# Hybrid attention layer: the scores of both diff softmaxes in alternating row groups, the second value product in its own head

## The diff under test

Both diff score sets are issued together. For each block of 128 queries the first softmax uses rows 0 to 31 of the array and the second rows 32 to 63, in turns, and each block goes to another PSUM bank: blocks 3 to banks 0 and 1, blocks 0 and 2 together to banks 2 and 3, blocks 1 to banks 4 and 5. VectorE and ScalarE go through the eight blocks in the same order, 3, 0, 2, 1. The transposed probabilities of both attentions now use banks 0 to 3 instead of 4 to 7. A whole gate tile follows the scores, and the third one is cut in two halves, one before the first value product and one between the transposes of the mixture and its value product, which is now made in the same head. On VectorE, the output of the latent attention is taken after the second scan, followed by that of the diff attention.

```diff
     merged_ready=(0, 0, 0, 12, 0, 0),
     ln_var=(0, 0, 0, 0, 4, 0), ln_root=(0, 0, 0, 0, 4, 4), ln_ready=(0, 0, 0, 0, 4, 0),
 )
-HEAD_BANK = dict(q=4, kv=5, d01=6, oa=4, C=7, qT=5, d23=4, kT=6, gate0=7, dq=4, dk=5, a1t0=4, a1t1=5, a1t2=6, a1t3=7,
-                 gate1=4, pv1=5, gate2=6, a2t0=4, a2t1=5, a2t2=7, a2t3=6, pv2=7)
+HEAD_BANK = dict(q=4, kv=5, d01=6, oa=4, C=7, qT=5, d23=4, kT=6, gate0=7, dq=4, dk=5, s1t1=4, s2t1=5, gate1=6, gate2=4,
+                 pv1=5, pv2=7)
 HEAD_FIRST, HEAD_PROJ = ("q", "kv"), ("d01", "oa", "C", "qT", "d23", "kT")
-HEAD_REST = ("gate0", "dq", "dk", "a1t0", "a1t1", "a1t2", "a1t3", "gate1", "pv1", "gate2", "a2t0", "a2t1", "a2t2", "a2t3")
-HEAD_USE, HEAD_COUNT = {}, {b: 4 * HEADS for b in range(4)} | {b: 0 for b in range(4, 8)}
+HEAD_REST = ("gate0", "dq", "dk", "s1t1", "s2t1", "gate1", "gate2", "pv1", "pv2")
+LOW = dict(B=0, s0=1, s12=2, a1=3, a2=4)
+HEAD_USE, HEAD_COUNT = {}, {b: len(LOW) * HEADS for b in range(4)} | {b: 0 for b in range(4, 8)}
+DIFF_ORDER = ((1, 3), (2, 3), (1, 0), (2, 0), (1, 2), (2, 2), (1, 1), (2, 1))
 
 
 def place(name, h):
...
         if ph == phase:
             return v + step * RAISED[name][k]
         v += HEAD_COUNT[int(name[4])] if ph == "heads" and name[:4] in ("full", "free") else steps * RAISED[name][k]
+
+
+def score_at(n, t):
+
+    if n == 0:
+        return t, 0, t
+    return {3: n - 1, 0: n + 1, 2: n + 1, 1: 3 + n}[t], P if t == 2 else 0, 4 + DIFF_ORDER.index((n, t))
 
 
 class Chain:
...
 
                 for t in range(TT):
                     pe.wait_ge(raised[ready], at(ready, "heads", {"exp_ready": 12, "mix_ready": 4}[ready] * (h % 2) + t + 1, h // 2))
-                    b = claim_head(pe, f"a{a}t{t}", h)
+                    claim(pe, t, "heads", low(f"a{a}", t, h))
                     for kb in range(t + 1):
-                        mm = pe.transpose(psum[:, b, kb * P:(kb + 1) * P], causal_part(p, t, kb * P, (kb + 1) * P), ident)
-                    mm.then_inc(full[b], 1)
+                        mm = pe.transpose(psum[:, t, kb * P:(kb + 1) * P], causal_part(p, t, kb * P, (kb + 1) * P), ident)
+                    mm.then_inc(full[t], 1)
 
             def weigh_values(h, a, v):
 
                 b = claim_head(pe, f"pv{a}", h)
                 for t in range(TT):
-                    emptied_head(pe, f"a{a}t{t}", h)
+                    emptied(pe, t, "heads", low(f"a{a}", t, h))
                     for kb in range(t + 1):
                         mm = pe.matmul(psum[:, b, t * 64:(t + 1) * 64], causal_part(pT, t, kb * P, (kb + 1) * P), v(kb),
                                        start=(kb == 0), stop=(kb == t))
...
                 for i in range(2):
                     for j in range(2):
                         lane = slice(32 * (2 * hh + j), 32 * (2 * hh + j) + 32)
-                        claim(pe, 2 * i + j, "heads", 4 * h)
+                        claim(pe, 2 * i + j, "heads", low("B", 2 * i + j, h))
                         pe.matmul(psum[:, 2 * i + j, :], bT[lane, i, c, :], uT[lane, c, :],
                                   start=True, stop=True).then_inc(full[2 * i + j], 1)
-                if h > 0:
-                    weigh_values(h - 1, 2, diff_values)
                 pe.wait_ge(w_diff_in, 48 * (c + 1))
 
                 def diff_product(t):
...
                     if k1 == KD:
                         mm.then_inc(full[b], 1)
 
-                def scores(q, k, n):
-                    for t in range(TT):
-                        claim(pe, t, "heads", 4 * h + 1 + n)
-                        pe.matmul(psum[:, t, 0:(t + 1) * P], q[:, t * P:(t + 1) * P], k[:, 0:(t + 1) * P],
-                                  start=True, stop=True).then_inc(full[t], 1)
+                def score(q, k, n, t):
+
+                    b, col, _ = score_at(n, t)
+                    return pe.matmul(psum[:, b, col:col + (t + 1) * P], q[:, t * P:(t + 1) * P], k[:, 0:(t + 1) * P],
+                                     start=True, stop=True)
 
                 emptied_head(pe, "qT", h)
                 emptied_head(pe, "kT", h)
-                scores(qT[0:96, :], kT[0:96, :], 0)
+                for t in range(TT):
+                    claim(pe, t, "heads", low("s0", t, h))
+                    score(qT[0:96, :], kT[0:96, :], 0, t).then_inc(full[t], 1)
                 gate_tile(0, 0, 4)
                 pe.wait_ge(raised["diff_ready"], at("diff_ready", "heads", hh + 1, c))
                 turn_head("dq", lambda t: diff_qkv[:, t, 0:64], 64)
...
                 gate_tile(0, 4, KD)
                 emptied_head(pe, "dq", h)
                 emptied_head(pe, "dk", h)
-                scores(dqT[0:32, :], dkT[0:32, :], 1)
+
+                for n, t in DIFF_ORDER:
+                    b, _, _ = score_at(n, t)
+                    lane = slice(32 * (n - 1), 32 * n)
+                    if t != 2:
+                        claim(pe, b, "heads", score_use(n, t, h)[1])
+                    mm = score(dqT[lane, :], dkT[lane, :], n, t)
+                    if t:
+                        mm.then_inc(full[b], 1)
+                gate_tile(1)
                 turn_p(h, 1, p0, "exp_ready")
-                gate_tile(1, 0, 4)
+                gate_tile(2, 0, 4)
                 weigh_values(h, 1, lambda kb: v_h[:, kb, :])
-                scores(dqT[32:64, :], dkT[32:64, :], 2)
-                gate_tile(1, 4, KD)
-                gate_tile(2)
                 turn_p(h, 2, p1, "mix_ready")
-
-            weigh_values(HEADS - 1, 2, diff_values)
+                gate_tile(2, 4, KD)
+                weigh_values(h, 2, diff_values)
+
             turn_oa(3)
             c_products(3)
 
...
                 take_diff(1)
                 act.drain().then_inc(raised["diff_copied"], 1)
 
-                def exps(n, p):
-
-                    for t in range(TT):
-                        act.wait_ge(raised["max_ready"], at("max_ready", "heads", 12 * hh + 4 * n + t + 1, c))
-                        act.activation(causal_part(p, t), causal_part(p, t), ACT.Exp, bias=softmax_st[:, n, t:t + 1],
-                                       scale=-1.0, accum_out=softmax_st[:, 3 + n, t:t + 1]).then_inc(raised["exp_ready"], 1)
+                def exp(n, t, p):
+
+                    act.wait_ge(raised["max_ready"], at("max_ready", "heads", 12 * hh + score_at(n, t)[2] + 1, c))
+                    act.activation(causal_part(p, t), causal_part(p, t), ACT.Exp, bias=softmax_st[:, n, t:t + 1],
+                                   scale=-1.0, accum_out=softmax_st[:, 3 + n, t:t + 1]).then_inc(raised["exp_ready"], 1)
 
                 def take_p(a, t):
-                    b = filled_head(act, f"a{a}t{t}", h)
-                    copy(causal_part(pT, t), psum[:, b, 0:(t + 1) * P]).then_inc(free[b], 1)
+                    filled(act, t, "heads", low(f"a{a}", t, h))
+                    copy(causal_part(pT, t), psum[:, t, 0:(t + 1) * P]).then_inc(free[t], 1)
 
                 def take_gate(j):
                     b = filled_head(act, f"gate{j}", h)
                     act.wait_ge(raised["gate_room"], at("gate_room", "heads", GATE_TILES * hh + j - 1, c))
                     act.activation(gout[:, (h + j) % 2, :], psum[:, b, :], ACT.Sigmoid, bias=gate_bias[:, j:j + 1]).then_inc(free[b], 1)
 
-                exps(0, p0)
+                for t in range(TT):
+                    exp(0, t, p0)
                 b = filled_head(act, "dq", h)
                 copy(dqT[0:64, :], psum[0:64, b, :]).then_inc(free[b], 1)
                 take_gate(0)
+                for n, t in DIFF_ORDER:
+                    exp(n, t, (p1, p2)[n - 1])
                 for t in range(TT):
                     take_p(1, t)
-                exps(1, p1)
-                exps(2, p2)
                 take_gate(1)
-                take_gate(2)
                 for t in range(TT):
                     take_p(2, t)
+                take_gate(2)
             take_oa(3)
 
             ch.reset()
...
                 ch.then(tt(dq[:, :, :, 4:8], t2[:, :, :, 4:8], t3[:, :, :, 0:4], ALU.add))
                 v.sem_inc(raised["diff_ready"], 1)
 
-                def maxima(n, p, scale):
-
-                    for t in range(TT):
-                        filled(v, t, "heads", 4 * h + 1 + n)
-                        v.sem_inc(tick, 1)
-                        v.tensor_tensor_reduce(out=causal_part(p, t), in0=psum[:, t, 0:(t + 1) * P],
-                                               in1=const("maskrow")[:, BANK - (t + 1) * P:BANK], scale=-scale, scalar=-NEG,
-                                               op0=ALU.add, op1=ALU.min,
-                                               accum_out=softmax_st[:, n, t:t + 1]).then_inc(raised["max_ready"], 1)
-                        v.wait_ge(raised["max_ready"], at("max_ready", "heads", 12 * hh + 4 * n + t + 1, c))
-                        v.sem_inc(free[t], 1)
+                def maximum(n, t, p, scale):
+
+                    b, col, k = score_at(n, t)
```

(50 more changed lines are left out.)

## The computation

```python
def _causal_attention(q, k, v, scale):          # in blocks of 128 queries
    s = einsum(q, k) * scale; s = where(causal, s, -1e30)
    return einsum(softmax(s), v)

# latent branch: q, k have 96 columns a head, v 64
o_a = _causal_attention(q, k, v, 96 ** -0.5)
# diff branch: two q and k of 32 columns a head, one v of 64
o_b = _causal_attention(q1, k1, v, scale) - lam * _causal_attention(q2, k2, v, scale)
merged = gates[0] * y_a + gates[1] * y_b + gates[2] * y_c
# gates = sigmoid(x @ w_in[gate columns] + b_gate), 3072 columns
```

## Where the time went without the edit

| | |
|---|---|
| median of 3 runs | 2507.52 us (2506.32 to 2522.2) |
| the profiled execution | 2504.2 us, span 2502.3 us |
| TensorE matmuls busy | 2158.1 us, 86% |
| VectorE, ScalarE, GpSimd busy | 34%, 22%, 23% |
| chain that ended last | PE 64%, DMA 27%, DVE 3% |
| scores on that chain (L786) | 4% |

### Its profile

One profiled execution on the slowest core, in us unless ns is written; L12 is line 12 of the kernel. 1 busy time (PEld: TensorE's weight loads), 2 busy tenths in 40 slices (PEclk: granted clock), 3 DMA queues, 4 the chain that ended last, 5 costly groups with the idle time before them and its releaser, 6 DMA issues.

```text
span 2502.3 us, 25296 instructions
## 1 busy us (share of the span) xinstructions
PE 2158.1 (86%) x9176; PEld 1127.4 (45%) x9176; DVE 846.6 (34%) x1965; ACT 559.0 (22%) x1135; POOL 584.5 (23%) x522
## 2 busy tenths in 40 slices
PE   5999999989979888888269999999899798888781
PEld 3666666644444332332036666666444433332220
DVE  3466565642331111110343654656323311110103
ACT  1444444410000000000324444444100100000003
POOL 1445554510000000000134465454100000000001
PEclk9999999989969999999689999999899699999896
DMA  6121212251649999999530212123506599999993
GB/s 190 39 68 52 80 39 68 101 223 42 252 168 425 426 426 426 425 425 422 155 115 30 86 50 64 44 63 110 223 34 260 224 425 425 425 426 427 426 382 124
DMA packets 147439, 551.36 MB, mean 220 GB/s; under 512 B 43233, under 2 KB 87009, under 8 KB 121697
## 3 DMA queue, kind: packets, MB, share of 16 engines
q1 hardware_dynamic: 138080, 532.76, 53.8%
q0 software_dynamic: 9216, 16.80, 1.8%
HBM read 526.44 MB, written 39.85 MB: 226 GB/s over the span
## 4 chain that ended last, share of the span: by engine, by line
PE 64%; DMA 27%; DVE 3%; SPq 2%; issue 1%; ACT 1%; POOL 1%; PEldq 1%; POOLq 0%; DVEq 0%; another core or an unknown queue 0%; ACTq 0%
PE psum L779 13%; PE psum L939 11%; DMA sb<-in_moe_w_up 9%; DMA sb<-in_moe_w_down 8%; DMA sb<-in_moe_w_gate 8%; PE psum L845 7%; PE psum L746 7%; PE psum L860 4%; PE psum L786 4%; PE psum L708 3%; PE psum L656 2%; PE psum L841 2%; PE psum L650 2%; PE psum L732 1%; PE psum L755 1%
## 5 line engine op out<-in xcount | busy, mean ns | idle before, releaser
L939 PE MATMUL psum<-sb 128*64 128x512 f32 x3072 | 726.7, 630 | 133.7 <-DMA sb<-in_moe_w_gate 71.0
L939 PEld LDWEIGHTS psum<-sb 128*64 128x64 f32 x3072 | 225.5, 144 | 610.9 <-issue 431.6
L989 ACT COPY sb<-psum 128x512 f32<-128x512 f32 (+5 forms) x436 | 208.7, 519 | 874.9 <-PE psum L962 326.0
L779 PE MATMUL psum<-sb 128*128 128x512 f32 x768 | 345.2, 599 | 0.0
L1557 DVE TENSOR_TENSOR sb<-sb,psum 128x512 f32<-128x512 f32 x32 | 22.0, 688 | 591.5 <-PE psum L939 591.5
L779 PEld LDWEIGHTS psum<-sb 128*128 128x128 f32 x768 | 143.2, 191 | 175.1 <-issue 175.1
L746 PE MATMUL psum<-sb 128*128 128x192 f32 x1024 | 175.3, 327 | 0.0
L845 PE MATMUL psum<-sb 128*128 128x512 f32 x384 | 171.8, 604 | 1.1 <-DVE sb L1409 1.1
L746 PEld LDWEIGHTS psum<-sb 128*128 128x128 f32 x1024 | 165.3, 190 | 1.5 <-issue 1.5
L1723 POOL DMA_INDIRECT sb<-x_mid,row_x x32 | 32.8, 1025 | 557.5 <-DVE row_x L1541 530.0
L1684 POOL TENSOR_TENSOR sb<-sb 128x512 f32<-128x512 f32 x32 | 40.6, 1269 | 377.1 <-DVEq L1373 306.4
(11 more groups left out here) (274 smaller groups left out, 2535.0 us busy)
## 6 DMA issues: line engine op xcount, KB each, us to landing
sb<-in_moe_w_gate SPq DMA_DIRECT2D x64, 2048.0 KB, 36.6
sb<-in_moe_w_up SPq DMA_DIRECT2D x64, 2048.0 KB, 37.6
sb<-in_moe_w_down SPq DMA_DIRECT2D x64, 2048.0 KB, 36.1
sb<-in_w_in SPq DMA_DIRECT2D x16, 1536.0 KB, 6.2
sb<-in_w_in SPq DMA_DIRECT2D x24, 512.0 KB, 6.0
gates_d<-sb SPq DMA_DIRECT2D x48, 256.0 KB, 2.0
sb<-gates_d SPq DMA_DIRECT2D x6, 2048.0 KB, 14.1
sb<-in_ssm_w_glu SPq DMA_DIRECT2D x8, 1024.0 KB, 8.2
```

Source lines behind the costliest of these rows:

```text
L779: mm = pe.matmul(psum[:, b, :], w_gate[:, k, j * P:(j + 1) * P], xT[:, k, :], start=(k == 0), stop=(k == KD - 1))
L939: mm = pe.matmul(psum[half, ebank[stage], :], lhs[:, k, half], w[:, i].rearrange("p k n -> p (k n)")[:, first(k):first(k) + BANK], start=( ...
L989: copy = lambda o, i: act.copy(o, i)
```

## Expected

It took TensorE to bound the stage over the heads, busy 47.79 of 48 us at a granted clock of 1.00. Saving 16 x 2.2 = 35 us on the scores gave 2472 us, range 2463 to 2486.

## Timing with the edit

Change in run time: -1.6%.

The changed kernel takes 2471.63 us (median of 4, 2469.68 to 2475.46) against 2506.92 us for the kernel before on the same chip: 35.3 us less, ratio 0.9843 with a 95% interval of 0.9805 to 0.9882. The forecast was 2472 us.

What follows compares the result with a forecast made beforehand.

Steps and rivals of the forecast that it cites:

- The term for the scores: Diff scores in the heads: both sets alternated between row groups take about 2.5 us, 2.2 us less each head.
- Transposes and value products: TensorE's work in the heads: claimed to keep its duration and only change places, the second value product moving one head earlier.
- small waits at most: TensorE in the heads: mixing ends near 183.5 us, TensorE needs it about 187, so hardly any waiting is expected.
- 3 spare us: Between VectorE's mixing and TensorE's turning of the mixture in a head: slack claimed to cover the later copies too.
- main term: Scores of the 16 heads: 2.2 us saved in each, 35 us in all.

## Looking back

### Why the time came out as forecast, and which steps were wrong

**The main cause, shown.** The change is faster because the scores of the two diff softmaxes run at the same time in two row groups of the array. Both sets take 2.36 us a head, where each alone took 2.35. With both sets put into the same row group, in the same order and banks, they took 4.51 us at full clock and the kernel 2512.95 us, ratio 0.9998 (0.9975 to 1.0021) to the kernel before, against 0.9843 (0.9805 to 0.9882) with two groups. (That kernel makes both softmaxes from the q and k of the first. Its result is another, but the number and shapes of its instructions are the same.) So no gain is left without the overlap. The Trainium skill, TensorEngine Tiling (Array Packing), Key Properties, says that different tiles can load weights and multiply in parallel; the trace agrees, with 4.51 us in one group against 2.36 in two.

**What the equal times do not show.** That one group lands on the time of before does not make the rest of the change worthless; several amounts balance there. With one group the granted clock fell behind the scores in 14 of the 16 heads, and its mean over the heads was 0.95 to 0.96 where the kernel before had 1.00. The heads of both layers took 871 us together and not 847, and TensorE's wait behind them, 10.8 us for GpSimd before, shrank to 0.4. Two groups side by side therefore save more than the overlap itself: they also keep the clock up where the same work in one stretch of a single group did not. The kernel before had its two sets apart, 2.35 us each, and lost the clock behind them in one head of each layer only.

**The term for the scores was right.** The forecast took 2.5 us for both sets, from the rate of other matmuls that already took turns between row groups, the B products of the state-space branch: 2.2 us less a head and 35 in all. Measured were 2.36, 2.34 less, 37.4 us in all. Such a rate from the same trace was good evidence.

**Transposes and value products did not keep their time.** The forecast had them unchanged. Where no new wait falls, a head went from 54.18 to 51.29 us, 2.9 less and not 2.34: about 0.5 us came from the transposes (2.18 us a head and not 2.65, with the small waits for ScalarE gone) and the value products. That is 9 us in all that the forecast did not have.

**The step that failed was "small waits at most".** The forecast said that 3 spare us would cover VectorE's mixing of the two softmaxes and the copies behind it. It took the durations of a head in which GpSimd was idle. Up to the mixing TensorE indeed waited for nothing, but in the first head of each pair without anything to spare: the transposes of the mixture began at 234.86 us, and the mixing ended at 235.02. The forecast did not follow what stands behind: the second scan, and behind that the copy that frees the bank of the k and v projection. In the first head of each pair GpSimd builds rotation tables just then. The mixing takes 4.5 us there and not 2.65 (in the kernel before it took 4.8), and because it now comes earlier, three products of the scan are caught as well, 4.4 us and not 2.1. TensorE waited 1.25 to 1.45 us in four heads of each layer, 10.5 us in all. Taking that copy before the scan removed the waits and gave 2457.51 us, where the changed kernel takes 2471.63. Moving the rotation tables behind GpSimd's other work, with VectorE's program untouched, gave 2453.38 us with the mixing at 2.65. The Trainium skill, GPSIMD Engine Reference, Specifications, says that GpSimd shares its SBUF interfaces with VectorE and contends with VectorE instructions that have two SBUF inputs; mixing and products are of that kind, and the trace agrees, 4.53 against 2.65 us.

**The clock was left out of the sum.** The granted clock fell once a layer in the heads in both kernels, at a cost of 3.5 us after and 1.7 before, 3.6 us net in all. With the copy taken earlier, and with the rotation tables made later, there were no such waits and it did not fall in the heads. That one of the waits caused the fall after the change is likely but was not separated: the other three in a layer had no fall behind them.

**Why the number was hit.** 37.4 for the scores and 9 for the rest of TensorE's work, less 10.5 for the waits, 3.6 for the clock and 1 for a longer wait for GpSimd at the end, is 31 us, as the two spans show (2502.3 to 2471.2); the medians differ by 35.3. The forecast of 35 us was right in its main term and lucky in the rest: 9 us of gain that it did not have stood against 15 us of loss that it did not have.

### What to carry to other kernels

Independent matmuls that use few rows are worth trying in turns between row groups and banks, and the price is best read from matmuls in the same trace that do so already. Look at the granted clock as well: here the same work in one group took not only 2.15 us more a head but also let the clock fall. When a change shortens one engine's stage, follow the other engines up to the last release that the next stage needs, not only to the first, and ask which engine's work slides beside which. When a forecast hits, add up the terms all the same: here 17.5 us of waits and lost clock hid in a sum that looked right. Making the rotation tables later, one moved line, took 18.3 us off.

### What was not expected of the hardware

- The granted clock fell while TensorE was busy for 5.00 of 5.00 us. Behind 4.5 us of matmuls in one 32-row group, with the rotation tables made later, its mean over a window of 5 us was 0.70, and the gate tile behind them took 8.8 to 9.8 us, not 7.13. This loss, 1.70 us in one head and 0.65 + 2.70 in the next, was as large as the 2.15 us of the overlap itself. It came in all 16 heads of that kernel, and in 14 of 16 with the tables at their old place. With as many matmuls in two groups, in 2.36 us, the clock stayed at 1.00 there. With the groups one after the other, in 3.54 us, it fell in 10 heads of 16, and in 2 of 16 when the latent output was also taken earlier. Whether the single group or the length of the stretch matters was not separated.
- Matmuls of another row group start ahead of earlier ones. With one set written behind the other, the second set started 1.19 us behind the first and before the first set's last block, and both took 3.54 us, not 4.51. The Trainium skill, TensorE: Matmul & The Clock Gate, The mechanism (Part 3), calls matmuls strictly first in, first out in start and end; the start times here (117.98 for the later one, 118.83 for the earlier) differ from that, and the measurement decides.
- VectorE's mixing took 1.7 times as long beside GpSimd's rotation tables (4.53 against 2.65 us), and its products up to 2.4 times (1.64 against 0.69 us). GpSimd's own table steps also grew, from 1.05 to as much as 1.49 us.
